# Twenty weight buffers, eight expert-row buffers and four split-weight buffers in place of eighteen, nine and five

**Trace summary.** The page is one execution under the profiler, slowest core; times in us unless marked ns, Lnnn a source line. Parts: engine busy times, 40 slices in busy tenths (PEclk is TensorE's granted clock), DMA queues, the critical chain, the costliest instruction groups (busy, mean ns, idle before and its releaser), DMA issues.

```text
span 765.4 us, 6416 instructions; the slowest of 8 cores (752.7 to 765.4 us)
## 1 busy us (share of the span) xinstructions
PE 548.7 (72%) x2120; PEld 268.4 (35%) x2120; DVE 458.0 (60%) x1026; ACT 190.8 (25%) x399; POOL 217.3 (28%) x215
## 2 busy tenths in 40 slices
PE   3899999996698887496669666968666777443333
PEld 2555676775254442232223222322222353100000
DVE  3466588986665856555658538648455421685554
ACT  5354596653031130020021200202000221211001
POOL 3100000004433234243455235435432000434520
PEclk9899999999699999987898779889999996655555
DMA  9999799999999999999999999999999999899995
GB/s 264 294 334 334 245 314 304 285 321 329 328 337 322 334 335 333 340 330 332 332 334 340 331 334 323 335 335 329 327 337 337 299 333 335 269 336 334 336 337 189
DMA packets 44769, 244.46 MB, mean 319 GB/s; under 512 B 5504, under 2 KB 5936, under 8 KB 24256
## 3 DMA queue, kind: packets, MB, share of 16 engines
q0 software_dynamic: 25984, 177.33, 69.4%
q1 hardware_dynamic: 18752, 66.72, 27.3%
HBM read 243.64 MB, written 0.39 MB: 319 GB/s over the span
## 4 chain that ended last, share of the span: by engine, by line
DMA 49%; PE 31%; DVE 9%; issue 4%; POOL 4%; ACT 2%; SPq 1%; another core or an unknown queue 1%; DVEq 0%; POOLq 0%; ACTq 0%
DMA uv<-experts,expert 28%; DMA one_hot<-one_hot 14%; PE ps L1222 10%; DMA raw<-stream 7%; PE ps L1066 4%; PE ps L1097 3%; POOL uv L415 3%; PE ps L1068 3%; PE ps L1067 3%; DVE w_lo L708 2%; PE ps L1247 2%; DVE uv L870 2%; PE ps L1133 1%; DVE diag L887 1%
## 5 line engine op out<-in xcount | busy, mean ns | idle before, releaser
L1222 PE MATMUL ps<-uv,diag 128*128 128x512 f32 x512 | 263.7, 657 | 59.0 <-DVE diag L887 58.0
L415 POOL DMA_INDIRECT uv<-experts,expert x158 | 187.0, 1183 | 343.3 <-PE ps L1222 213.2
L870 DVE CUSTOM_DVE_ANT_0 uv<-uv,h_sb 128x1024 f32<-128x1024 f32 x160 | 195.6, 1222 | 91.5 <-DMA uv<-experts,expert 91.3
L1222 PEld LDWEIGHTS ps<-uv,diag 128*128 128x128 f32 x512 | 99.2, 207 | 215.2 <-DVE diag L887 108.8
L538 ACT ACTIVATE act_v<-dot 128x1 f32<-128x1 f32 x160 | 32.3, 202 | 345.9 <-DVE dot L870 344.2
L708 DVE TENSOR_TENSOR w_lo<-raw,w_hi 128x1024 fp32r<-128x1024 f32 x72 | 85.8, 1221 | 44.1 <-ACT w_hi L480 43.7
L887 DVE TENSOR_SCALAR diag<-ident,act_v,gate 128x128 f32<-128x128 f32 x128 | 50.2, 393 | 97.1 <-ACT act_v L538 97.1
L480 ACT ACTIVATE w_hi<-raw 128x1024 fp32r<-128x1024 f32 x72 | 76.0, 1063 | 58.7 <-DMA raw<-stream 16.8
L1228 PE MATMUL ps<-uv,diag 128*32 128x256 f32 x256 | 34.6, 635 | 64.4 <-DVE diag L887 64.4
L1247 PE MATMUL ps<-one_hot,rel_b 32*16 32x512 f32 x16 | 15.1, 1043 | 58.0 <-DMA one_hot<-one_hot 58.0
L1066 PE MATMUL ps<-w_hi,hT_hi 128*128 128x512 f32 x96 | 41.8, 435 | 6.3 <-DVE hT_lo L735 4.4
(11 more groups left out here) (222 smaller groups left out, 532.0 us busy)
## 6 DMA issues: line engine op xcount, KB each, us to landing
raw<-stream SPq DMA_DIRECT2D x124, 512.0 KB, 16.3
gb<-ln_gb POOLq DMA_DIRECT2D x8, 384.0 KB, 9.9
uv<-experts,expert POOLq DMA_INDIRECT x158, 21.0
keys<-keys POOLq DMA_DIRECT2D x2, 1024.0 KB, 17.8
ws_rows<-ws_rows POOLq DMA_DIRECT2D x1, 768.0 KB, 15.3
x_sb<-x_win SPq DMA_DIRECT2D x1, 512.0 KB, 3.6
gain<-mix SPq DMA_DIRECT2D x1, 512.0 KB, 4.9
ws<-ws POOLq DMA_DIRECT2D x1, 512.0 KB, 10.3
```

Of the source, the lines that this page charges most:

```text
L415: pool.indirect_dma_start(uv[:, n % UV, :], None, a[f"experts{layer}"], bass.IndirectOffsetOnAxis(expert[:, s:s + 1], 0)).then_inc(uv_in[n ...
L870: nc.vector.tensor_tensor_reduce(uv[:, r, 0:D], uv[:, r, 0:D], h[:], 1.0, 0.0, ALU.mult, ALU.add, dot[:, s:s + 1]).then_inc(dot_done, 1)
L1222: mm = nc.tensor.matmul(ps[:, ACC + half, :], diag[:, at_diag, :], uv[:, r, D + half * HALF:D + (half + 1) * HALF], start=s == 0, stop=last)
```

**Timings so far.**

| | before |
|---|---|
| time, median of 3 runs | 766.58 us (765.19 to 770.1) |
| the profiled execution: span of its slowest core | 765.4 us |
| TensorE busy | 548.7 us (72%) |
| VectorE busy | 458.0 us (60%) |
| ScalarE busy | 190.8 us (25%) |
| GpSimd busy | 217.3 us (28%) |
| moved by DMA | 244.46 MB, mean 319 GB/s |
| chain that ended last | DMA 49%, PE 31%, DVE 9% |

**Reference program.**

```python
def gmlp_mixer(h, w_in, b_in, ln_g, ln_b, w_s, b_s, w_out, b_out):
    z = jax.nn.gelu(h @ w_in + b_in, approximate=False)      # 1024 -> 6144
    u, v = jnp.split(z, 2, axis=-1)
    v = layernorm(v, ln_g, ln_b)
    ...
    return (u * sv) @ w_out + b_out                           # 3072 -> 1024

def block_fn(args):                                           # in peer_ffn
    xb, eb, gb = args
    u_sel = jnp.take(u_table, eb, axis=0)
    v_sel = jnp.take(v_table, eb, axis=0)
    act = jax.nn.gelu(jnp.einsum('td,tkd->tk', xb, u_sel), approximate=False) * gb
    return jnp.einsum('tk,tkd->td', act, v_sel)

for layer in range(2):
    x = x + (gmlp_mixer if layer == 0 else swa_mixer)(rmsnorm(x, ...), ...)
    x = x + peer_ffn(rmsnorm(x, ...), ...)
```

**Change tried.** The depths of three rings change. The rings of `w_hi` and `w_lo` end where the eight row buffers end (32 KB and then 2 x 4 x 4 KB a partition), and `raw` grows by 8 KB a partition as the row buffers shrink by 8 KB.

```diff
-RAW = 18
-RING = 5
-AHEAD = 4
+RAW = 20
+RING = 4
+AHEAD = 3
 
 EXT_AFTER = 2
-UV = 9
+UV = 8
```

**Predicted.** The prediction took DMA transfers to bound the kernel. Its terms, -3.1 + 1.2 + 0.8 = -1.1 us, gave 765.5 us, with a range of 759 to 774 us.

**After the run.** The edit cost 1.4% of the run time.

| | before | after |
|---|---|---|
| time, median | 765.88 us (762.93 to 770.1, 4 runs) | 778.05 us (771.64 to 796.09, 4 runs) |
| ratio after / before | | 1.0143, 95% interval 1.0105 to 1.0181 |
| the profiled execution: span of its slowest core | 765.4 us | 769.7 us |
| TensorE busy | 548.7 us (72%) | 545.5 us (71%) |
| VectorE busy | 458.0 us (60%) | 459.3 us (60%) |

The change makes the kernel 1.4% slower: 0.0143 x 765.88 us is 11.0 us. The profiled execution is the quickest of the four (771.64 us), so its trace shows the smallest form of the loss: its span is only 4.3 us above the one profiled before.

A forecast was written before the change was run, and what follows sets the result against it.

The forecast's parts named there:

- Eight row buffers should cost little: Expert rows of layer 0: longer one_hot waits come mostly out of queued transfers; plus 0.8 us for thinner cover.
- the way to the other side: one_hot rounds: one buffer less lets transfers run dry, about 1.3 us each, 776 us; slower by over 1% had chance 0.13.
- Its opening: Split stage and layer 0 expert rows: transfers bound the kernel, DMA share 0.98 to 1.00, no engine needed all the time.
- Two more weight buffers fill the hole in the value products: Layer 0 value products, 60 to 90 us: two 512 KB chunks go out in idle DMA time, minus 3.1 us.
- Splitting three ahead costs one split: Split stage: one chunk less in store when VectorE becomes the limit, charged as one split, plus 1.2 us.

**Why the prediction was wrong.**

**The main cause.** An expert slot is one row fetch, issued by GpSimd into a row buffer, and TensorE's work on it, which frees the buffer. The eight `one_hot` loads of layer 0 (64 KB each, needed by the matmul `L1247`, the product) form a ring with these slots: a load goes out only behind the row fetch of a certain slot, that fetch waits for a row buffer, and TensorE may not pass a certain slot before the load has landed. With eight row buffers in place of nine, the fetch ahead of the load waits for one slot more, and each of seven rounds grows from 25.5 to 26.7 us on the slowest cores, 8.3 us in all. Eight row buffers alone made the kernel slower by 1.77% (13.5 us). With each load issued one slot earlier, still with eight buffers, the loss was 0.12%, no measurable one; and nine buffers with each load issued one slot later lost 1.36% (0.34 to 2.39%) with nothing else changed. It is the distance in slots between load and product that costs, and not the number of bytes that the buffers hold.

**"Eight row buffers should cost little", charged at 0.8 us: this step failed.** Alone they cost 13.5 us (9.1 to 18.0). The prediction saw that the load moves one slot nearer to its product, and let the longer wait be paid out of queued transfers: while TensorE stands, the fetches in flight go on. For that the load's own time would have to fall by as much as the ring gained. From the end of a product to the issue of the next load the kernel before takes 10.6 to 11.4 us, the mean of seven rounds on each core, and the changed kernel 12.7 to 13.5 us: some 2 us more on every core. On the slowest cores it is 11.2 against 13.4 us, and there the time from issue to product fell by only 1.0 us, from 12.4 to 11.4 us. The rest, 1.2 us a round, is the loss. The transfers then had to wait for the ring: the DMA share in that stretch fell from 0.99 to 0.96 and the rate from 333 to 319 GB/s.

The trace before the change already had the warning. Its chain of what ended last went through all eight loads while the DMA share was 0.99. So the transfers (8 fetches of 1.05 MB at 333 GB/s, an estimate of 25.2 us) and the ring (25.5 us measured) had nearly the same period. A share near 1 said that the transfers were full; it did not say that the ring had slack. The prediction named the right mechanism as the way to the other side, with 1.3 us a round and 776 us, but gave all outcomes slower by over 1% a chance of 0.13. Its opening is also too strong. It said that no engine is needed all the time in the split stage, but from 150 to 166 us TensorE was busy for 15.94 of 16 us and VectorE for 15.79. No term of its sum hangs on that.

**"Two more weight buffers fill the hole in the value products", minus 3.1 us: not refuted.** The hole at 60 to 90 us closed (share 0.89 to 0.99), and it came back with eighteen buffers (0.86 to 0.92). With the two buffers taken out again the changed kernel took 1.0227 of the time before in place of 1.0143, so they are likely worth something, some 6 us by the quotient, but the intervals of the two overlap narrowly and the size is open. On four of the eight cores a new hole stands at 187 to 212 us (0.79 to 0.85). There the first row fetch goes out at 188.1 to 189.7 us, on the other four cores at 183.5 to 186.0 us. Such holes are not due to the two buffers alone: with eighteen buffers, and nothing changed but loads issued one slot later, a core whose first fetch went out at 189.6 us has one too (0.80). And the changed kernel with its loads one slot earlier has a deeper one (0.68) without the loss. Whether fetching more weights ahead makes the hole deeper, and so gives back part of the gain, no run separates.

**"Splitting three ahead costs one split", plus 1.2 us: right in kind, too small.** The stretch from the last value product to the first query product grew from 86.5 to 88.5 us in the traces, by 2.0 us, and the split rings alone measured 1.0023 (0.9993 to 1.0054), some 1.7 us.

**Together.** The split rings alone (1.7 us) and the row buffers alone (13.5 us) add up to 15.2 us, and the kernel that holds both, with eighteen weight buffers, took 17.2 us more than the kernel before (13.0 to 21.4). The whole change took 11.0 us more (8.0 to 13.9). The 6 us of the two weight buffers are the difference of these last two, and not a measurement of their own.

**What to carry to other kernels.**

Before a ring of buffers is made shallower, list what else is placed by counting its slots: a side load that was far enough ahead with nine buffers is one slot too near with eight. Where the chain that ended last goes through a small load in every round, its ring is a limit, even if the transfers are full at the same time; compare the period of the ring with that of the transfers before its growth is taken to be covered by slack. Here the cure was not depth but the place of the load: one slot earlier gave back 1.1 of the 1.43%.

**What was not expected of the hardware.**

A `one_hot` load is 64 KB, and with the row fetches in flight its median was 11.3 to 12.5 us from issue to landing; one row buffer fewer took only 1.2 us off it, while the median of a row fetch fell by 3.1 us, from 21.0 to 17.9 us. The Trainium skill, in DMA: Bandwidth & Descriptors, section Anatomy of one DMA, has a fit of 2.0 us and bytes at 436 GB/s for one DMA, which would be an estimate of 2.2 us here. These traces do not agree with it for a load that goes out while others are in flight, and no run here has such a load alone. A small load in a full stream is to be costed from a row of the same trace, not by its size.

In the changed kernel the cores fell into two sets: on cores 0, 3, 5 and 6 a round took 25.7 to 25.8 us with loads of 10.6 to 11.4 us, on cores 1, 2, 4 and 7 it took 26.4 to 26.7 us with loads of 11.3 to 11.9 us, and the spans were 755.1 to 759.2 and 767.1 to 769.7 us. Of each couple 0 and 1, 2 and 3, 4 and 5, 6 and 7 one was quick and one slow. The Trainium skill, in HBM Reference, section Specifications (TRN2), states that the two cores of a pair share the bandwidth of their memory. That one of two sharing cores gets ahead and takes the other's rate would fit this trace, if the couples are such pairs; no run here tested it. It is not so in every run: with nine row buffers and the loads one slot later both cores 0 and 1 had long rounds, 26.6 and 27.0 us. The part from product to next load differs little between the two sets (12.7 to 13.5 us on all eight cores); what differs is the load.
